# Partial sums of the first output projection, made in the last attention group's steps

## What was changed

For token tiles 0 to 2 and output quarters 0 and 1 (six tiles), the sum over heads 0 to 5 and 8 to 15 is made in the last group's steps, from step 12 on, in pieces of three matmuls (the last of two), two pieces a step, in one of the three banks of the projection tiles. VectorE adds each onto the residual rows. In the projection itself these six tiles have only heads 6 and 7 left. The residual rows of tiles 0 to 2 are loaded at the last group's second step, two of them into slab buffers; the slabs of layer 1 that go there are loaded once the rows are stored. The order of the tiles changes, so that the second half of the weights is needed from the third tile on instead of the ninth. Semaphores were put together to free the two new ones; one wait of VectorE early in the kernel now covers one more kind of load.

```diff
+EARLY = [(i_, q_) for i_ in range(3) for q_ in (0, 1)]
+EARLY_HEADS = [hd_ for hd_ in range(16) if hd_ not in (6, 7)]
+def early_part(ev):
+    if not open_:
+        if not early_:
+            return
+        open_.append((new_tile("P", 7, *early_.pop(0)), 0))
+    tile, k = open_.pop()
+    if 3 * k + 3 < len(EARLY_HEADS):
+        ev.append(("P", (tile[1], k)))
+        open_.append((tile, k + 1))
+    else:
+        ev.append(tile)
...
+            if g_ == 7 and s_ >= 12 and not todo_:
+                early_part(ev_)
...
+        def pe_early(pe, T, k):
+            kind, g, i, q = TILE[T]
+            if k == 0:
+                wait_bank(pe, T)
+                pe.wait_ge(s_ea, ACT_EV[TURN_TILE[6, 1, 0]])
+            for hd in EARLY_HEADS[3 * k:3 * k + 3]:
+                if (i, q) == EARLY[0]:
+                    pe.wait_ge(s_wo[0][hd // 4], 16)
+                ins = pe.matmul(out=banks[T % 3][:, :], lhsT=mixT[:, hd, i * 128:(i + 1) * 128], rhs=wo(hd, q),
+                                start=(hd == 0), stop=(hd == 15))
+            if hd == 15:
+                ins.then_inc(s_pt, 1)
...
+            elif kind == "P":
+                if i == 0:
+                    dve.wait_ge(s_hx[HP_BUF[hh]], 16)
+                cs = slice(i * 512, (i + 1) * 512)
+                dve.tensor_tensor(out=hpb[HP_BUF[hh]][:, cs], in0=bk[:, :], in1=hpb[HP_BUF[hh]][:, cs], op=ALU.add
+                                  ).then_inc(s_ed, 1)
...
+                elif what == "Z" and g == 7 and x == 1:
+                    sp.wait_ge(s_pt, SLAB_END[30] + 1)
+                    sp.wait_ge(f_z, 2 * NSTEP * 3)
+                    for i in range(3):
+                        load_residual(sp, i)
...
+        hpb += [slab_raw[k].bitcast(F32) for k in (2, 0)]
...
-        OUT0_SEQ = [(i, q) for i in range(4) for q in (0, 1)] + [(i, q) for i in range(4) for q in (2, 3)]
+        OUT0_SEQ = [(3, 0), (3, 1)] + [(i, q) for i in range(3) for q in (2, 0, 3, 1)] + [(3, 2), (3, 3)]
...
-        HP_BUF = (0, 1, 2, 3, 0, 1, 0, 1, 0)
+        HP_BUF = (4, 5, 2, 3, 0, 1, 0, 1, 0)
...
         def pool_out0(pool):
-            for k in range(3):
+            load_v1(pool, 2)
+            for k in range(2):
+                pool.wait_ge(s_xn1, k + 1)
+                pool.wait_ge(s_hs[4 + k], 16)
                 load_v1(pool, k)
...
-                for hd in range(16):
-                    if t in (0, 8) and hd % 4 == 0:
-                        pe.wait_ge(s_wo[t // 8][hd // 4], 16)
+                heads = (6, 7) if (i, q) in EARLY else range(16)
+                for hd in heads:
+                    if t == 2 and hd % 4 == 0:
+                        pe.wait_ge(s_wo[1][hd // 4], 16)
                     ins = pe.matmul(out=banks[4 + t % 4][0:rows, :], lhsT=mixT[:, hd, i * 128:i * 128 + rows], rhs=wo(hd, q),
-                                    start=(hd == 0), stop=(hd == 15))
+                                    start=(hd == heads[0]), stop=(hd == heads[-1]))
...
-            dve.wait_ge(s_lnw, 16)
+            dve.wait_ge(s_clf, 80)
```

More of the change, by code:

```diff
@@ L149, with close_early @@
 turns_ = []
+EARLY = [(i_, q_) for i_ in range(3) for q_ in (0, 1)]
+EARLY_HEADS = [hd_ for hd_ in range(16) if hd_ not in (6, 7)]
+open_ = []
+def early_part(ev):
[9 more added lines that the diff above has]
+        ev.append(tile)
+def close_early(ev):
+    while open_:
+        early_part(ev)
+early_ = list(EARLY)
 def add_values(ev, g, s):
@@ L161, in add_values @@
             pp != last or all((g, "H", c) in GATE_OF for c in range(base // 128, base // 128 + 4)))
+    if kind == "c":
+        close_early(ev)
     ev.append(("V", s))
@@ L196 @@
             if part_ == 0 and turns_ and (s_ == 0 or s_ >= turns_[0][3] + 2):
+                close_early(ev_)
                 ev_.append(new_tile("M", *turns_[0][0:3]))
@@ L204 @@
                 add_values(ev_, g_, s_ - lag_)
+            if g_ == 7 and s_ >= 12 and not todo_:
+                early_part(ev_)
     assert not todo_
     if g_ == 7:
+        close_early(ev_)
+        assert not early_
         ev_.append(new_tile("M", *turns_[0][0:3]))
@@ L214, in on_dve @@
     kind, g, a, i = TILE[T]
-    return kind in "KVQSXO"
+    return kind in "KVQSXOP"
 def on_act(T):
@@ L513, in build_program @@
         s_bf = sem("forget_bias_landed")
-        s_lnw = sem("layernorm_weights_landed")
         s_cst2 = sem("const_landed")
@@ L531, in build_program @@
         s_lfo = sem("logf_stored")
-        s_clf = sem("cache_logf_landed")
+        s_clf = sem("cache_logf_and_layernorm_weights_landed")
         s_csuf = sem("cache_suffix_steps")
@@ L556, in sp_norm0 @@
                 sp.dma_start(out=cst_f[:, 1:NCST, :], in_=cst[:, 128:].rearrange("p (a b) -> p a b", a=NCST - 1)).then_inc(s_cst2, 16)
-                sp.dma_start(out=lngbT, in_=lngb).then_inc(s_lnw, 16)
+                sp.dma_start(out=lngbT, in_=lngb).then_inc(s_clf, 16)
                 for b in range(4):
@@ L645, in dve_forget @@
                 dve.memset(csuf[:, 7, :], 0.0).then_inc(s_csuf, 1)
-                dve.wait_ge(s_clf, 64)
+                dve.wait_ge(s_clf, 80)
                 for t in range(6, -1, -1):
@@ L744, in pe_tile @@
             bk = banks[T % 3]
-            wait_bank(pe, T)
+            if kind != "P":
+                wait_bank(pe, T)
             if kind == "X":
@@ L753, in pe_tile @@
                 ins.then_inc(s_pt, 1)
+                return
+            if kind == "P":
+                pe_early(pe, T, (len(EARLY_HEADS) - 1) // 3)
                 return
@@ L1341, in pe_window @@
                     pe_tile(pe, x)
+                elif what == "P":
+                    pe_early(pe, *x)
                 elif what == "N":
@@ L1455, in build_program @@
         hpb += [KT[k].rearrange("p a b -> p (a b)").bitcast(F32)[:, 0:D] for k in range(2)]
+        hpb += [slab_raw[k].bitcast(F32) for k in (2, 0)]
         s_wo = [[sem(f"w_out0_{a}{j}_landed") for j in range(4)] for a in range(2)]
-        s_hx = [sem(f"residual{b}_landed") for b in range(4)]
-        s_hs = [sem(f"residual{b}_stored") for b in range(4)]
+        s_hx = [sem(f"residual{b}_landed") for b in range(6)]
+        s_hs = [sem(f"residual{b}_stored") for b in range(6)]
         s_op = sem("out0_quarter_made")
@@ L1464, in build_program @@
         s_h1 = sem("h1T_half_made")
-        OUT0_SEQ = [(i, q) for i in range(4) for q in (0, 1)] + [(i, q) for i in range(4) for q in (2, 3)]
+        OUT0_SEQ = [(3, 0), (3, 1)] + [(i, q) for i in range(3) for q in (2, 0, 3, 1)] + [(3, 2), (3, 3)]
         OUT0_SEQ += [(i, q) for i in range(4, 9) for q in range(4)]
-        OUT0_NO = {iq: t for t, iq in enumerate(OUT0_SEQ)}
-        HP_BUF = (0, 1, 2, 3, 0, 1, 0, 1, 0)
+        OUT0_LAST = [max(t for t, iq in enumerate(OUT0_SEQ) if iq[0] == i) for i in range(9)]
+        HP_BUF = (4, 5, 2, 3, 0, 1, 0, 1, 0)
         HP_USE = [HP_BUF[0:i + 1].count(HP_BUF[i]) for i in range(9)]
@@ L1484, in pool_out0 @@
         def pool_out0(pool):
-            for k in range(3):
+            load_v1(pool, 2)
+            for k in range(2):
+                pool.wait_ge(s_xn1, k + 1)
+                pool.wait_ge(s_hs[4 + k], 16)
                 load_v1(pool, k)
         def sp_out0(sp):
-            for i in range(4):
+            for i in range(3, 6):
                 load_residual(sp, i)
@@ L1492, in sp_out0 @@
                 store_hp(sp, i)
-                if i < 2:
-                    load_residual(sp, i + 4)
-                elif 4 <= i < 7:
+                if 4 <= i < 7:
                     load_residual(sp, i + 2)
@@ L1501, in load_residual @@
             b = HP_BUF[i]
-            if i >= 4:
+            if i >= 6:
                 before = max(k for k in range(i) if HP_BUF[k] == b)
@@ L1509, in store_hp @@
             rows = own_rows(i)
-            sp.wait_ge(s_hp, OUT0_NO[i, 3] + 1)
+            sp.wait_ge(s_hp, OUT0_LAST[i] + 1)
             sp.dma_start(out=hp_scr[i * 128:i * 128 + rows, :], in_=hpb[HP_BUF[i]][0:rows, :]).then_inc(s_hs[HP_BUF[i]], 16)
         def wait_hp_stored(eng):
-            for b in range(4):
+            for b in range(6):
                 eng.wait_ge(s_hs[b], 16 * HP_BUF.count(b))
@@ L1521, in pe_out0 @@
                     pe.wait_ge(s_hp, t - 3)
-                for hd in range(16):
-                    if t in (0, 8) and hd % 4 == 0:
-                        pe.wait_ge(s_wo[t // 8][hd // 4], 16)
+                heads = (6, 7) if (i, q) in EARLY else range(16)
+                for hd in heads:
+                    if t == 2 and hd % 4 == 0:
+                        pe.wait_ge(s_wo[1][hd // 4], 16)
                     ins = pe.matmul(out=banks[4 + t % 4][0:rows, :], lhsT=mixT[:, hd, i * 128:i * 128 + rows], rhs=wo(hd, q),
-                                    start=(hd == 0), stop=(hd == 15))
+                                    start=(hd == heads[0]), stop=(hd == heads[-1]))
                 ins.then_inc(s_op, 1)
-                if i and q == 3:
```

(45 more changed lines are left out.)

## The program it belongs to

```python
D_MODEL = 2048; FOX_HEADS = 8; SB_HEADS = 8; HEAD_DIM = 128
fo = fox_prompt(fq, fk, fv, logf_p)
so = sb_prompt(sq, sk, sv)
mix = jnp.concatenate([fo * jax.nn.silu(fz), so * jax.nn.silu(sz)], axis=-1)
hp = hp + jnp.einsum('bsn,nd->bsd', mix, w_out0)      # the projection of this change
# layer 1
u, v, z = c_project(rmsnorm(hp, norm1_g), w_in1, sgu_ln_g, sgu_ln_b)
```

## Where the time went without the edit

| | us |
|---|---|
| time, median of 3 runs (lowest, highest) | 2301.86 (2300.78, 2302.91) |
| the profiled execution's own time | 2301.05 |
| its span, slowest core (6) | 2299.5 |
| spans of the 8 cores | 2290.2 to 2299.5 |
| TensorE busy, share of the span | 2208.4, 96% |
| VectorE busy | 633.1, 28% |
| ScalarE busy | 779.3, 34% |
| first output projection's line (L1525) in the chain that ended last | 5% |
| TensorE's mean granted clock, 8 cores | 0.986 to 0.991 |

### One profiled run, no edit

One profiled execution on the slowest core, in us unless ns is written; L12 is line 12 of the kernel. 1 busy time (PEld: TensorE's weight loads), 2 busy tenths in 40 slices (PEclk: granted clock), 3 DMA queues, 4 the chain that ended last, 5 costly groups with the idle time before them and its releaser, 6 DMA issues.

```text
span 2299.5 us, 49423 instructions; the slowest of 8 cores (2290.2 to 2299.5 us)
## 1 busy us (share of the span) xinstructions
PE 2208.4 (96%) x17341; PEld 1549.1 (67%) x17452; DVE 633.1 (28%) x1324; ACT 779.3 (34%) x2189; POOL 436.9 (19%) x603
## 2 busy tenths in 40 slices
PE   5799999999999999999799999999999999999998
PEld 4666767667677777777544788886666666655564
DVE  4641111111112444444534200033312221211114
ACT  4426555555554434343611344441000000001111
POOL 1022323323231111110110011142233233210000
PEclk9899999999999999999899999999999999999999
DMA  9844434434344655547983343436644544446354
GB/s 229 215 76 66 83 68 85 76 64 82 70 85 80 116 91 97 107 82 130 150 210 138 83 79 59 72 57 98 98 77 77 95 75 78 72 75 142 71 117 156
DMA packets 107384, 228.85 MB, mean 100 GB/s; under 512 B 16784, under 2 KB 42000, under 8 KB 101392
## 3 DMA queue, kind: packets, MB, share of 16 engines
q0 software_dynamic: 63936, 142.63, 38.6%
q1 hardware_dynamic: 40176, 80.66, 11.3%
q10 hardware_dynamic: 3040, 2.39, 0.3%
HBM read 331.48 MB, written 36.77 MB: 160 GB/s over the span
## 4 chain that ended last, share of the span: by engine, by line
PE 92%; DMA 3%; issue 2%; ACT 2%; DVE 1%; ACTq 0%; POOL 0%; DVEq 0%; POOLq 0%; SPq 0%
PE bank L1803 21%; PE bank L776 16%; PE bank L769 13%; PE bank L1739 11%; PE bank L2021 11%; PE bank L1525 5%; PE bank L1091 1%; DMA arena<-w_in 1%; PE bank L1281 1%; PE bank L1098 1%; PE bank L1010 1%; PE bank L1130 1%; DMA o_sv<-arena 1%; PE bank L1096 1%; PE bank L1201 1%
## 5 line engine op out<-in xcount | busy, mean ns | idle before, releaser
L776 PE MATMUL bank<-arena 128*128 128x256 bf16 (+2 forms) x3840 | 454.8, 276 | 24.0 <-ACT arena L860 12.1
L1803 PE MATMUL bank<-arena 128*128 128x368 bf16 (+1 forms) x3072 | 477.6, 317 | 0.0
L776 PEld LDWEIGHTS bank<-arena 128*128 128x128 bf16 (+1 forms) x3840 | 377.2, 100 | 86.4 <-issue 29.7
L1803 PEld LDWEIGHTS bank<-arena 128*128 128x128 bf16 x3072 | 297.9, 98 | 169.4 <-issue 0.2
L769 PE MATMUL bank<-arena 128*128 128x368 bf16 (+3 forms) x1764 | 303.1, 325 | 2.8 <-issue 1.9
L1739 PE MATMUL bank<-arena 128*128 128x256 bf16 (+1 forms) x2304 | 255.2, 273 | 1.5 <-DVE arena L1570 1.5
L2021 PE MATMUL bank<-arena 128*128 128x448 bf16 (+5 forms) x1440 | 250.5, 337 | 0.0
L1739 PEld LDWEIGHTS bank<-arena 128*128 128x128 bf16 (+1 forms) x2304 | 226.1, 99 | 30.3 <-issue 7.0
L769 PEld LDWEIGHTS bank<-arena 128*128 128x128 bf16 x1792 | 164.0, 98 | 119.6 <-issue 1.2
L2021 PEld LDWEIGHTS bank<-arena 128*128 128x128 bf16 (+1 forms) x1440 | 142.1, 99 | 108.2 <-issue 3.0
L460 POOL DMA_DIRECT2D arena<-w_in x192 | 104.4, 560 | 568.9 <-PE bank L1739 312.5
(11 more groups left out here) (179 smaller groups left out, 2060.2 us busy)
## 6 DMA issues: line engine op xcount, KB each, us to landing
arena<-w_in POOLq DMA_DIRECT2D x320, 256.0 KB, 8.6
arena<-xall SPq DMA_DIRECT2D x24, 1024.0 KB, 9.9
arena<-w_out POOLq DMA_DIRECT2D x12, 896.0 KB, 17.0
arena<-csk POOLq DMA_DIRECT2D x16, 512.0 KB, 5.6
arena<-csv POOLq DMA_DIRECT2D x16, 512.0 KB, 5.4
arena<-cfk POOLq DMA_DIRECT2D x16, 512.0 KB, 6.2
arena<-cfv POOLq DMA_DIRECT2D x16, 512.0 KB, 8.3
arena<-w_out POOLq DMA_DIRECT2D x8, 1024.0 KB, 14.5
```

The source lines that it names most:

```text
L776: ins = pe.matmul(out=bk[0:rows, 0:264 if n == 1 else 256], lhsT=hT[:, c, t0:t0 + rows], rhs=w[:, c, :], start=(c == 0), stop=(c == 15))
L1803: ins = pe.matmul(out=o, lhsT=slab[:, k, wc], rhs=h1T[:, k, t0:t1], start=(k == 0), stop=(k == 15))
```

## Expected

TensorE was taken to bound the kernel, at 96% of the span. 18.4 us leaving the projection plus 2.1 us from its faster start minus 8.1 us of longer steps gave 12.4 us saved: 2290 us, range 2282 to 2300.

## On the chip

About level: a run takes 0.49% less time than it did.

| | before | changed |
|---|---|---|
| time, median of 6 runs, us | 2304.0 | 2291.45 |
| lowest run, us | 2300.78 | 2289.86 |
| ratio | | 0.9951, 95% interval 0.9940 to 0.9962 |
| the profiled execution's own time, us | 2301.05 | 2293.18 |
| span of the slowest core, us | 2299.5 (core 6) | 2291.6 (core 1) |

The change makes the kernel 0.49% faster: 0.0049 x 2304 = 11.3 us, by the interval 8.8 to 13.8 us. Single runs of either kernel in which the cores of a die were granted a lower clock are left out of the ratio, though not of the medians.

The account below looks back on a forecast made before the run.

Parts of the forecast that it names:

- one term of the sum, 2.1 us: Projection's first 49 matmuls, 12.81 us at the low clock, should take 10.74 us: about 2 us more saved.
- The matmuls leave the projection: First output projection: 84 matmuls of 512 columns at 0.219 us each leave it, 18.4 us less there.
- The steps grow by 8.1 us: Last group's steps from number 12: 4.1 us more TensorE work than fits, plus an estimated 4 us of in-order waits.
- The 3.18 us wait: Last group's steps: example of TensorE waiting in order for VectorE and ScalarE, behind the 4 us estimate.
- The clock gives back part of the cost: Later steps: at full clock, old work 19.8 us plus new 18.4 makes 38.2 us, 4.1 more than the stretch has.
- its slower case: Last steps: clock stays low, late weights add 6 us; 21.5 us against 18.4 saved, about 2305 us; slower 0.05.
- A weight quarter could arrive late: Last group's steps: residual rows load alongside output weights and caches on full DMA queues; could stall TensorE for some us.

## Looking back

### Why the prediction was right, and in which terms it was off

The kernel was forecast at 2290 us with 12.4 us saved by the sum, and took 2291.45 us, by the ratio of the runs 11.3 us (8.8 to 13.8) less than before. Direction, size and place were right; one term of the sum, 2.1 us, didn't come. By the stretches of the profiled executions the change saved 9.7 us and not 12.4: the 2.1 us are missing, and 0.6 us of what the leaving matmuls were to bring. That the timed 11.3 us lies nearer to the forecast than this is the spread of the runs, and so partly luck.

**The main cause.** 84 matmuls of 512 columns left a stage in which TensorE is always busy at a mean clock of 0.98, the first output projection, and went to one in which it was idle 11.4 of 39.4 us and was granted 0.70 of its clock: the last attention group's later steps, from the first load of the weights' second half to the projection's first matmul. There these early matmuls cost 8 us instead of 18. With the early sums alone taken back, and the new order, loads and semaphores kept, the kernel took 1.0004 (0.9994 to 1.0014) times the time before, and the projection 133.7 us against 133.6 before: no other part of the change brings anything.

**The matmuls leave the projection: 18.4 us forecast.** The projection went from 133.6 to 115.8 us, 17.8 us less. Right within 0.6 us, and 0.3 of these are the pace: four whole tiles, 64 matmuls, took 13.81 us, 0.2158 us each, and 84 of them are 18.1 us.

**The steps grow by 8.1 us, as 4.1 us of TensorE's own overflow and 4 us for waits in order, evictions and pieces that don't fit.** The total was right: the later steps grew from 39.4 to 47.5 us (8.3 us when counted from the group's first steps). So was the size of the idle time. The forecast had 8.4 us of it before and 4 us after; from the scores of step 11 to the projection, on the mean of the cores, TensorE was idle 8.2 of 35.5 us before and 4.6 of 43.7 us after. What was wrong is its cause: no row shows pieces or evictions making these waits. On the slowest core there is no wait from the first early matmul to the last, and all 4.3 us of idle time come after it, in the last steps, which get no early matmuls. (The 3.18 us wait that the forecast named as an example lies ahead of step 12 and outside the sum.) An experiment says the same. With each early matmul cut to a quarter of its columns, and the same pieces, waits and evictions, the later steps took 40.9 us. So TensorE's own time for the other three quarters cost 6.6 us, and all the rest, with the narrow matmuls in it (an estimate of 4.7 us, 84 x 0.056, from 16 transposes of 128 columns in 0.89 us), 1.5 us. The old waits before the first piece and after the last stayed, and 47.5 - 39.8 = 7.7 us of idle time in the later steps with them.

**The clock gives back part of the cost, if it is granted.** The forecast counted on the full clock for the nearly filled engine, and its slower case on a clock that stays at 0.77; the first came nearly true. The mean clock of the later steps went from 0.70 to 0.93, and on the slowest core it was 1.00 from 1123 to 1159 us. In the means the 18.1 us of new work, counted at the full clock, divide into three (an estimate, as the first early matmuls still ran slowly): 8.1 us made the stretch longer, 11.4 - 7.7 = 3.7 us filled idle time, and the remaining 6.3 us came out of the old matmuls, whose busy time fell from 28.0 to 39.8 - 18.1 = 21.7 us. So the clock gave nearly twice what the gaps gave. The Trainium skill, "TensorE: Matmul & The Clock Gate", section "What's actually happening", says that the throttled state is the default and that activity releases it; by that rule filling gaps speeds up the old work too, and the trace agrees (0.70 to 0.93).

**The projection would start at the full clock, 2.1 us more: this step failed.** Its first 10 us had a mean clock of 0.77 after and 0.80 before, and on the slowest core the first 104 matmuls took 24.65 us where the full pace gives 22.4. The early matmuls end near 1152 us, and in the 11 us up to the projection TensorE waits again for VectorE and ScalarE, then for the join of all engines (the clock was 1.00 up to 1159 us, 0.67 in the next 4 us, 0.50 in the projection's first 4). With one early tile held back for the last steps the mean clock of the first 10 us was still 0.77 and the projection still took 115.8 us. On all 8 cores its first 2 us were still granted 0.50. The chain between the last of these matmuls and the projection, 3.7 us on the slowest core, has 1.8 us of gaps itself.

**A weight quarter could arrive late behind the residual rows.** Half right. No core of the changed kernel waited for a load in these steps. But with the early sums taken back and the rows still loaded early, TensorE waited 1.2 to 3.5 us on every core for the cached values, whose loads landed 12.9 us after issue on the slowest core (median of three) and not 8.6. Loading the residual rows early is the likely cause, though no run undid it alone. The Trainium skill, "DMA: Bandwidth & Descriptors", section "Issuing engines are not separate DMA queues", says that loads issued by different engines run on the same 16 DMA engines and interleave. By it a load moved onto another queue still takes from the rest, and the trace agrees: SyncE issued the residual rows, GpSimd the cached values, and the engines' busy share ahead of these went from 0.46 to 1.05.

**Open.** Whether the cost of the early matmuls bends because the room runs out, or because of their spacing: with half of them, one piece a step instead of two, the steps grew by 3.0 us, and the other half cost 5.3. The two weren't tried apart. Where the 1.5 us beside TensorE's own time go, narrow matmuls, evictions or early loads, is open too.

### What to carry to other kernels

Work of TensorE that is ready early is worth moving out of a saturated stage into one that waits on other engines: here 18 us of matmuls cost 8 us there. When you size it, count the low clock of the receiving stage as room beside its idle time (here 6.3 us against 3.7 us). Don't count on a warm start of the next stage: filler that ended 3.7 us before it didn't bring one.

### What the runs showed of the hardware

The granted clock rose and fell several times within one stage. On the slowest core of the changed kernel, stretches of 4 us, from the first early matmuls on and then around the join:

```profile
core 1: us, PE busy (x) PEld busy (x) DVE busy (x) ACT busy (x) POOL busy (x), PEclk, DMA share, GB/s
1119.01:1123.01 4.00, 3.97 (x31) 3.13 (x32) 1.97 (x6) 3.22 (x7) 0.00 (x0) 0.57 0.99 143
1123.01:1127.01 4.00, 4.00 (x40) 2.29 (x37) 1.51 (x7) 0.54 (x2) 0.53 (x1) 1.00 1.09 202
...
1155.01:1159.01 4.00, 3.27 (x42) 2.14 (x42) 2.13 (x6) 3.11 (x7) 0.00 (x0) 1.00 0.98 183
1159.01:1163.01 4.00, 1.86 (x34) 1.45 (x32) 1.93 (x9) 1.45 (x5) 0.00 (x0) 0.67 0.41 76
1163.01:1167.01 4.00, 4.00 (x10) 1.43 (x11) 0.00 (x0) 0.00 (x0) 2.13 (x4) 0.50 0.38 137
1167.01:1171.01 4.00, 4.00 (x19) 1.76 (x18) 0.69 (x1) 0.00 (x0) 0.00 (x0) 0.98 1.04 268
```

It was low after a wait of 3.18 us for VectorE that ends where the first of these stretches begins, was up once the pieces had closed the gaps, and fell again in the last chain of waits. Ten matmuls of 512 columns fit into 4 us at 0.50 and nineteen at 0.98. A busy share of 100% at 0.50 is thus half of the work: the column PEclk has to be read with the busy time.
